# Scores of a decayed linear attention: three levels of a tree replaced by a diagonal and seven bands

**Trace summary.** How to read it: one execution, slowest core, us unless ns; L and a number is a source line. 1 busy time by engine, 2 the same in 40 slices (tenths; PEclk the granted TensorE clock), 3 DMA queues, 4 the chain that set the end, 5 groups by cost and what they waited for, 6 DMA issues and landing times.

```text
span 2798.9 us, 37190 instructions
## 1 busy us (share of the span) xinstructions
PE 2784.6 (99%) x12599; PEld 2312.3 (83%) x12599; DVE 2209.7 (79%) x2671; ACT 1432.3 (51%) x1670; POOL 16.6 (1%) x41
## 2 busy tenths in 40 slices
PE   9999999999999999999999999999999999999998
PEld 7888888888888888888888888888888888888887
DVE  7766766676678999999998778686878778886886
ACT  6444444344445656555555545454545445554554
POOL 2000000000000000000000000000000000000000
PEclk9999999999999999999999999999999999999999
DMA  7655555555556666666666666666666666666665
GB/s 246 206 178 175 183 180 178 174 185 180 178 177 194 204 202 196 213 201 196 202 202 218 202 213 215 198 217 191 217 212 212 204 210 216 234 214 222 225 214 200
DMA packets 417892, 565.57 MB, mean 202 GB/s; under 512 B 25857, under 2 KB 288642, under 8 KB 417666
## 3 DMA queue, kind: packets, MB, share of 16 engines
q1 hardware_dynamic: 417618, 563.25, 63.1%
q0 software_dynamic: 176, 1.06, 0.1%
HBM read 556.33 MB, written 7.87 MB: 202 GB/s over the span
## 4 chain that ended last, share of the span: by engine, by line
PE 98%; DVE 1%; ACT 0%; DVEq 0%; issue 0%; DMA 0%; ACTq 0%
PE PS L1505 14%; PE PS L1507 14%; PE PS L1506 14%; PE QL L1644 13%; PE QL L1643 13%; PE QL L1642 13%; PE PS L1642 4%; PE PS L1644 4%; PE PS L1643 4%; PE QL L1548 1%; PE QL L1530 0%; PE PS L1490 0%; DVEq L830 0%; PE PS L1530 0%; PE QL L1484 0%
## 5 line engine op out<-in xcount | busy, mean ns | idle before, releaser
L851 DVE TENSOR_TENSOR QS<-RP,QS 128x1024 fp32r<-128x1024 f32 x452 | 548.9, 1224 | 357.1 <-ACT QS L529 342.8
L529 ACT ACTIVATE QS<-RP 128x1024 fp32r<-128x1024 f32 x420 | 444.8, 1060 | 622.7 <-PE PS L1507 614.7
L1642 PE MATMUL QL<-QS,U 128*128 128x512 f32 x1566 | 610.1, 390 | 0.0
L1644 PE MATMUL QL<-QS,U 128*128 128x512 f32 x1566 | 609.3, 389 | 0.0
L1643 PE MATMUL QL<-QS,U 128*128 128x512 f32 x1566 | 609.2, 389 | 0.0
L1505 PE MATMUL PS<-QS,U 128*128 128x512 f32 x1276 | 505.0, 396 | 0.5 <-DVE QS L851 0.5
L1507 PE MATMUL PS<-QS,U 128*128 128x512 f32 x1276 | 497.0, 390 | 0.0
L1506 PE MATMUL PS<-QS,U 128*128 128x512 f32 x1276 | 496.9, 389 | 0.0
L645 ACT ACTIVATE QS<-QF 128x1024 fp32r<-128x1024 f32 (+1 forms) x266 | 263.2, 997 | 340.7 <-DVE QF L1174 211.0
L1644 PEld LDWEIGHTS QL<-QS,U 128*128 128x128 f32 x1566 | 293.9, 188 | 61.0
L1642 PEld LDWEIGHTS QL<-QS,U 128*128 128x128 f32 x1566 | 294.0, 188 | 60.7
(11 more groups left out here) (270 smaller groups left out, 3033.1 us busy)
## 6 DMA issues: line engine op xcount, KB each, us to landing
RP<-in_w_in SPq DMA_DIRECT2D x1024, 256.0 KB
RP<-in_w_in SPq DMA_DIRECT2D x256, 512.0 KB
RP<-in_w_out SPq DMA_DIRECT2D x128, 512.0 KB
RP<-in_w_branch_a SPq DMA_DIRECT2D x64, 512.0 KB
RP<-in_w_branch_b SPq DMA_DIRECT2D x64, 512.0 KB
XR<-in_x SPq DMA_DIRECT2D x16, 256.0 KB, 4.2
XS<-in_x SPq DMA_DIRECT2D x7, 512.0 KB, 6.4
merged_rows<-GA SPq DMA_DIRECT2D x7, 512.0 KB, 6.1
```

The lines of the kernel that those rows point to most:

```text
L529: act.activation(WS[s][:, :, 0:OW], RAW[s][:, :, :], ACT.Copy).then_inc(hi_ready, 1)
L851: dve.tensor_tensor(WS[s][:, :, OW:2 * OW], RAW[s][:, :, :], WS[s][:, :, 0:OW], ALU.subtract).then_inc(lo_ready, 1)
L1642: pe.matmul(bank, top, w[:, 0:OW], start=start, stop=False)
L1644: return pe.matmul(bank, low, w[:, 0:OW], start=False, stop=stop)
```

**Old kernel.**

- time, median of 3 runs: 2800.85 us (2800.69 to 2801.6)
- profiled execution, time / span: 2800.62 us / 2798.9 us
- TensorE matmul busy: 2784.6 us, 99%
- VectorE busy: 2209.7 us, 79%
- ScalarE busy: 1432.3 us, 51%
- GpSimd busy: 16.6 us, 1%
- DMA: 565.57 MB, mean 202 GB/s
- granted TensorE clock: 0.999
- chunks split at L851, each multiplied at L1505 to L1507: 452

**Computes.**

```python
f = lb + (1.0 - lb) * jax.nn.sigmoid(a_f.astype(f32))
log_f = jnp.log(f)
k = 1.0 - f
...
# within a chunk, b = cumsum(log_f):
diff = b[:, :, :, None, :] - b[:, :, None, :, :]
decay = jnp.exp(jnp.where(causal, diff, -jnp.inf))
scores = jnp.einsum('bhtd,bhsd,bhtsd->bhts', qc, kc, decay)
o_intra = jnp.einsum('bhts,bhse->bhte', scores, vc)
```

**Patch.** Levels 1, 2 and 4 no longer go through TensorE: scores inside blocks of eight tokens are computed as a diagonal and seven bands. Here tokens lie on the partitions. Band j holds, for source token s, the product over features of the query at s + j, the gates between and the key at s. VectorE forms the product with DT (one minus the gate) and the query times the gate as the difference of the two; GpSimd issues a DMA that moves this tile down by one partition (127 rows of 2 KB, inside the on-chip memory) for the next band; ScalarE sums each product over features with accumulating activations; VectorE puts the sums into AD through a shifted identity. Slot j makes band j, slot j + 1 sums it, slot j + 2 puts it in. The mask of the last level now selects everything outside the blocks of eight. The tree's running products PRE and SUF are still made for all levels.

```diff
+L0 = 3
+NL = len(LEVELS) - L0
+BANDS = 2 ** L0
...
+        QD = [GB[:, j, :].rearrange("p (b c) -> p b c", b=2) for j in range(2)]
+        QW = at("QW", [P, 2, T], region_m)
+        QV = at("QV", [P, 2, T], region_m + 2 * T * 4)
...
@@ gpsimd
+            for n in range(NP * (BANDS - 1)):
+                pool.wait_ge(band_ready, n + 1)
+                pool.dma_start(QV[0:P - 1, :, :], QW[1:P, :, :]).then_inc(band_moved, 16)
@@ scalar
+            def band_sums(a, j):
+                if j < BANDS - 1:
+                    act.wait_ge(band_ready, (BANDS - 1) * a + (j + 1))
+                else:
+                    act.wait_ge(band_made, a + 1)
+                for h in range(2):
+                    for b in range(2):
+                        at_g = 20 + 4 * (j % 2) + 2 * h + b
+                        part = QD[j % 2][:, b, h * P:(h + 1) * P]
+                        op = act.activation(part, part, ACT.Copy, accum_out=ST[:, at_g:at_g + 1])
+                op.then_inc(band_summed, 1)
             def attention(a, slot):
+                if 1 <= slot <= BANDS:
+                    band_sums(a, slot - 1)
@@ vector
             def produce(n):
-                if m < P:
+                if L0 <= n and m < P:
...
-            def diagonal(a):
-                dve.wait_ge(oml_loaded, 16)
-                row = OML[:, bass.ds(a * T, T)].unsqueeze(1).broadcast_to([P, 2, T])
-                dve.tensor_tensor(DT[:, :, :], DT[:, :, :], row, ALU.mult)
-                after()
-                dve.tensor_reduce(ST[:, 20:24].rearrange("p (h b) -> p b h", b=2),
-                                  DT[:, :, :].rearrange("p b (h e) -> p b h e", h=2), AX.X, ALU.add)
-                after()
-            def diagonal_in():
-                eye = IDN[:, :].bitcast(U32).unsqueeze(1).broadcast_to([P, 4, P])
-                dve.copy_predicated(AD[:, :, :], eye, ST[:, 20:24].unsqueeze(2).broadcast_to([P, 4, P]))
+            def band(a, j):
+                if j == 0:
+                    dve.wait_ge(oml_loaded, 16)
+                    row = OML[:, bass.ds(a * T, T)].unsqueeze(1).broadcast_to([P, 2, T])
+                    dve.tensor_tensor(DT[:, :, :], DT[:, :, :], row, ALU.mult)
+                    after()
+                else:
+                    dve.wait_ge(band_moved, 16 * ((BANDS - 1) * a + j))
+                q = GA[:, :, 0:T] if j == 0 else QV[:, :, :]
+                product = QD[j % 2]
+                op = dve.tensor_tensor(product, q, DT[:, :, :], ALU.mult)
+                if j == BANDS - 1:
+                    op.then_inc(band_made, 1)
+                else:
+                    after()
+                    dve.tensor_tensor(QW[:, :, :], q, product, ALU.subtract).then_inc(band_ready, 1)
+            def band_in(a, j):
+                dve.wait_ge(band_summed, BANDS * a + (j + 1))
+                dve.tensor_copy(ST[:, 28:32], ST[:, 20 + 4 * (j % 2):24 + 4 * (j % 2)])
+                after()
+                values = ST[:, 28:32].unsqueeze(2).broadcast_to([P, 4, P - j])
+                eye = IDN[:, 0:P - j].bitcast(U32).unsqueeze(1).broadcast_to([P, 4, P - j])
+                dve.copy_predicated(AD[:, :, j:P], eye, values)
+                after()
...
             def attention(a, slot):
-                if slot == 1:
-                    diagonal(a)
-                    diagonal_in()
-                if 2 <= slot < 10:
+                if L0 + 2 <= slot < 10:
                     consume(a, slot - 2)
+                if 2 <= slot < BANDS + 2:
+                    band_in(a, slot - 2)
                 if slot == 9:
                     scores(a)
                 if slot < 8:
                     produce(slot)
+                if slot < BANDS:
+                    band(a, slot)
...
-                        dve.tensor_tensor(DT[:, :, :], DT[:, :, :], GA[:, :, 0:T], ALU.mult)
@@ tensor
             def attention(a, c):
-                if (c % 2 == 0 and 4 <= c < 18) or c == 19:
+                if (c % 2 == 0 and 4 + 2 * L0 <= c < 18) or c == 19:
```

More of the change, by code:

```diff
@@ L183, in build @@
         SSQ = sb("SSQ", [P, 2, NM])
-        ST = sb("ST", [P, 24])
+        ST = sb("ST", [P, 32])
         RS = sb("RS", [P, 5, 4])
@@ L197, in build @@
         XB = [b[:, 0:T] for b in (PS[1][:, 0, :], PS[1][:, 1, :], SC[0], SC[1], OB, SS)]
-        EPS_WRITTEN, IDN_WRITTEN, N_CONSTS = 1, 3, 35
+        EPS_WRITTEN, IDN_WRITTEN, N_CONSTS = 1, 3, 6 + 4 * (NL - 1) + 1
         raw_loaded = [sem(f"raw_loaded{i}") for i in range(RING)]
@@ L225, in build @@
         diag_gate = sem("diag_gate")
+        band_ready = sem("band_ready")
+        band_moved = sem("band_moved")
+        band_made = sem("band_made")
+        band_summed = sem("band_summed")
         x_turned = sem("x_turned")
@@ L498, in _ @@
             n_written = 6
-            for n, m in enumerate(LEVELS[:7]):
+            for n, m in enumerate(LEVELS[L0:7], L0):
                 for two in range(2):
@@ L508, in _ @@
                     n_written += 2
-            v = level_mask(7)
+            v = level_mask(7).rearrange("p (j r) -> p j r", r=BANDS)
             pool.affine_select(out=v, in_=v, compare_op=ALU.is_ge, fill=0.0, base=-1,
-                               pattern=[[1, P]], channel_multiplier=-1).then_inc(consts, 1)
+                               pattern=[[BANDS, P // BANDS], [0, BANDS]], channel_multiplier=-1).then_inc(consts, 1)
             pool.wait_ge(oml_copied, 1)
@@ L605, in branch @@
                         else:
-                            act.wait_ge(level_ready, 8 * a + 8)
+                            act.wait_ge(level_ready, NL * a + NL)
                         gates(i)
@@ L975, in produce @@
                 s_left, s_right = halves(SUF[:, :], m)
-                if m < P:
+                if L0 <= n and m < P:
                     q_right = QX[:, :, :].rearrange("p g (n two m) -> p g n two m", two=2, m=m)[:, :, :, 1, :]
-                if m < P:
                     for h in range(2):
                         side = KL[:, n % 2, (1 - h) * T:(2 - h) * T].rearrange("p (b n two m) -> p b n two m", b=2, two=2, m=m)[:, :, :, 1, :]
-                        op = dve.tensor_tensor(side, q_right[:, 2 * h:2 * h + 2],
-                                               p_right.rearrange("p (g n) m -> p g n m", g=4)[:, 2 * h:2 * h + 2], ALU.mult)
-                else:
+                        dve.tensor_tensor(side, q_right[:, 2 * h:2 * h + 2],
+                                          p_right.rearrange("p (g n) m -> p g n m", g=4)[:, 2 * h:2 * h + 2], ALU.mult)
+                elif m == P:
                     q_right = QX[:, :, :].rearrange("p (h two) x -> p h two x", two=2)[:, :, 1, :]
[L985 to L990, removed]
+                    dve.tensor_tensor(halves(KL[:, n % 2, :], m)[1], q_right, p_right, ALU.mult)
+                if n >= L0:
+                    dve.tensor_tensor(halves(KL[:, n % 2, :], m)[0], halves(K[:, :], m)[0], s_left,
+                                      ALU.mult).then_inc(level_ready, 1)
                 if m == T // 2:
@@ L1102, in branch @@
                     for c in (2 * slot, 2 * slot + 1):
-                        if a is not None and c == 2 * slot + 1 and 2 <= slot < 10:
-                            dve.wait_ge(level_done, 8 * a + slot - 1)
+                        if a is not None and c == 2 * slot + 1 and L0 + 2 <= slot < 10:
+                            dve.wait_ge(level_done, NL * a + (slot - L0 - 1))
                         if a is not None and c == 19:
@@ L1141, in branch @@
                             dve.tensor_copy(VEC0[0:KB, :], SS[0:KB, 0:P]).then_inc(oml_copied, 1)
+                            dve.memset(QV[:, :, :], 0.0)
                         dve.wait_ge(diag_gate, i + 1)
-                        dve.tensor_tensor(DT[:, :, :], DT[:, :, :], GA[:, :, 0:T], ALU.mult)
                     if slot == 15:
@@ L1533, in attention @@
             def attention(a, c):
-                if (c % 2 == 0 and 4 <= c < 18) or c == 19:
+                if (c % 2 == 0 and 4 + 2 * L0 <= c < 18) or c == 19:
                     n = 7 if c == 19 else (c - 4) // 2
-                    pe.wait_ge(level_ready, 8 * a + (n + 1))
-                    if n >= 2:
-                        pe.wait_ge(level_read, 8 * a + (n - 1))
+                    pe.wait_ge(level_ready, NL * a + (n - L0 + 1))
+                    if n >= L0 + 2:
+                        pe.wait_ge(level_read, NL * a + (n - L0 - 1))
                     if n == 7:
@@ L1551, in attention @@
                 if c == 19:
-                    pe.wait_ge(level_read, 8 * a + 7)
+                    pe.wait_ge(level_read, NL * a + (NL - 1))
                     turn(SC[0], [CS[:, b, :] for b in range(2)], scores_turned)
                 if c == 22:
-                    pe.wait_ge(level_read, 8 * a + 8)
+                    pe.wait_ge(level_read, NL * a + NL)
                     pe.wait_ge(scores_ready, a + 1)
```

**After the run.** New time over old: 1.0067, so slower.

The changed kernel takes 2819.39 us (median, 2818.66 to 2820.72) against 2800.82 us: slower by 18.6 us, ratio 1.0067, 95% interval [1.0054, 1.0079]. The profiled execution took 2818.66 us, its span is 2816.9 us, its mean granted TensorE clock 0.997 where it was 0.999.

What follows compares the result with a forecast made beforehand. TensorE, busy 99% of the span, was taken to set the end. From 2801 us, removed matmuls took off 11, VectorE's lag added 25 and the transfer 16: 2831 us, range 2789 to 2880, slower given 0.69.

Steps and rivals of the forecast that it cites:

- 48 removed matmuls: On TensorE, matmuls of three of seven small levels go; all 112 hold 25 us, so these give back 10.8 us.
- VectorE's lag: VectorE falls some 6 us behind by slot 7, so TensorE waits about 3 us a pass, 25 us in eight passes.
- transfer of 254 KB: Each band waits 5 us for a move inside the chip, costing slots 1 and 2 another 2 us a pass, about 16 us.
- VectorE's slots: VectorE needs 4.9 to 5.9 us for slots 0 to 2, 6.7 to 7.1 us for 3 to 7; TensorE 5.35 to 5.8 us.
- the ring of four chunks: Lead between VectorE and TensorE, said to cover about 2.7 us of the lag beyond one slot's attention work.
- The other side: The ring's lead and the second half's idle absorb the whole lag; only removed matmuls count, 2790 us; faster given 0.23.

**Why the prediction was right, and which terms were off.**

The forecast was slower, 2831 us (2789 to 2880); measured were 2819.4 us, against 2800.8 before. Its mechanism holds: the main cause of the loss is that VectorE's own band work makes it late, slot by slot, until TensorE, which set the end before, stops once in each pass. With all band work left out the kernel took 2788.6 us, so the bands cost 30.8 us. With four bands instead of eight it took 2794.6 us and TensorE did not wait for VectorE in any of these passes.

The sum, term by term. "Filled" means that eight idle matmuls stand in TensorE's order just before the place where it waits, so that it does not stand still there:

| term | forecast us | measured us | how measured |
|---|---|---|---|
| 48 removed matmuls | -11 | -12.3 | no band work: 2788.6 against 2800.9 |
| VectorE's lag | +25 | +21.0 | no transfer and the wait filled: 2809.7 against 2788.6 |
| transfer of 254 KB | +16 | +4.6 | wait filled, with and without the transfer: 2814.2 against 2809.7 |
| slower clock after the wait | not counted | +5.2 | with and without filling: 2819.4 against 2814.2 |
| sum | +30 | +18.5 | |

The measured terms are differences along one chain of kernels, so they add up to the whole by construction.

- *The removed matmuls.* The chain's share gave 0.225 us each; left out, they gave back 0.23 us each in the eight passes, 11.0 us of the 12.3. The step was right.
- *VectorE's slots.* A slot is the work beside two chunks of weights. The forecast counted 4.9 to 5.9 us for slots 0 to 2 and 6.7 to 7.1 us for slots 3 to 7 on VectorE, against 5.35 to 5.8 us on TensorE: some 6 us behind by slot 7. In the trace after, slots 1 and 2 take 5.2 and 5.95 us and slots 3 to 7 take 6.5 to 7.0 us; slot 0 takes 6.6 us, 0.9 us of it a wait for ScalarE. TensorE's slots take 5.44 to 5.90 us. VectorE falls 5.7 us behind in slots 1 to 7. The step was right.
- *What TensorE waits for.* The forecast let TensorE wait about 3 us a pass because the ring of four chunks would cover only 2.7 us of the lag. The size was near (2.3 us in an ordinary pass, 2.8 us in the last), the place was wrong. TensorE stops at the transpose of CS, the tile of gathered scores, after chunk 19. It needs level 6 there, and VectorE reads that level only after the low parts (its share of a chunk's splitting) of chunks 20 and 21. With the transpose one chunk later and the same work, the kernel took 2801.1 us, and the ring's own wait, for the low part of chunk 20, was 0.68 us. So 18.3 of the 30.8 us hung on one place in TensorE's order: a dependency of the attention ran out before the ring. That this term came near its forecast (+21.0 against +25) is partly luck, since the wait that was forecast, the ring's, is 0.68 us and not 3 us once the other is out of the way.
- *The transfer.* This is the term that was mis-sized most. The step was "I take 5 us", from a load of 256 KB that landed in 4.2 us, plus GpSimd's issue and the traffic of the weights. The transfer landed 2.9 us after its issue, with the weights moving beside it; in the pass looked at, 3.8 us lie between the end of the subtraction and the product that waits for the transfer. VectorE has 2.4 us of low parts and a level's work to do meanwhile, so it waited 0.7 us in slot 1 and nowhere later. The Trainium skill, "DMA: Bandwidth & Descriptors", section "Anatomy of one DMA — SWDGE (gpsimd) path", gives a fixed 2.0 us plus the bytes at 436 GB/s. An estimate by that page is 2.6 us for 254 KB; the trace's 2.9 us is nearer to it than to the load from main memory on which the forecast leaned.
- *The clock.* The forecast counted a wait as only its length. In three of the eight passes of the trace the granted clock was half, 1.2 GHz, for some 3.4 us after the wait, which adds 1.5 us to an ordinary pass (96.55 against 95.0 us). Eight idle matmuls in the wait, with everything else alike, brought 5.2 us back. The Trainium skill, "TensorE: Matmul & The Clock Gate", section "What's actually happening", says that the clock has these two levels and follows how busy the engine has recently been. The trace agrees on the levels, 0.50 and 1.00; but waits of the same length were followed by either, so the length of the wait alone does not decide here. This loss was not forecast, and in the sum it makes up for part of what the transfer's term had too much.
- *The other side.* The strongest way to a faster kernel was that the lag would be absorbed and only the removed matmuls count, 2790 us. With four bands that was nearly so (2794.6 us, about 2 us above the time without any cost of the bands). With eight bands it was not, neither with the transpose after chunk 19 (2819.4 us) nor with it one chunk later (2801.1 us, 12.5 us above the kernel without bands).

The last pass loses more than the others: in the changed kernel it takes 99.4 us where it takes 92.3 us without the bands. In it VectorE also splits seven summed tiles in slot 1 (2.95 us), and TensorE waits for the operands of two levels (0.8 us in all) and then 2.8 us for CS, with the slow clock after that. What the split alone adds was not tried.

**What to carry to other kernels.**

Work moved from the engine that sets the end to one that keeps step was free here only up to a lag, and what that lag may be was set not by the depth of the ring but by the earliest place where the full engine asks for something late. Add up the slots of the helper, compare with the slots of the leader, then look for every wait in the leader's order, not only for the one on the main stream. Such a cost had a threshold: half of the bands cost about 2 us here and all of them 30.8 us, and moving one small transpose by a chunk gave 18.3 us back. A wait of TensorE can cost more than its length, so look at the granted clock behind it before judging an experiment by its time alone.

**What the hardware showed that was not expected.**

- Waits of nearly the same length were followed by half clock in some passes and by full clock in others: two of seven waits of 2.30 to 2.36 us in the changed kernel, and the last one, 2.76 us. With the transfer taken out, the waits were shorter, 1.92 to 2.02 us, and were followed by it more often, five of seven (the last, 2.73 us, was not). This hid that kernel's gain: 2819.2 us, where the same step brought 4.6 us once the clock was kept up. Why one wait is followed by it and another not stays open.
- 254 KB moved by one partition inside the on-chip memory landed in 2.9 us (2.8 to 3.3 us in 56 transfers), while 16 loads of 256 KB from main memory by the other queue took 4.8 us (3.7 to 5.9), later in the same trace.
